# The keys' x comes transposed, its root mean squares are taken in the first stage, its tiles are modulated in eight blocks, and the sampled rows' product stands at the front of both key and value stages

## The chip, the cores and the metric

The kernel runs as one program on 8 cores of one Trainium2 chip, each core on its own share of the rows; nothing passes between cores. The metric is the device time of the slowest core in microseconds (us). A core has TensorE (PE, matrix products and transposes), VectorE (DVE), ScalarE (ACT), GpSimd (POOL) and SyncE (SP), and 16 DMA engines. Every engine works through its own list of instructions in order: an instruction that waits for a semaphore holds up all that stand behind it on that engine, and this holds for the transfers that SP issues too.

## The reference

One decoder layer: x (2048 prompt rows of 1024, and 8 x 4 sampled rows) is normalized, modulated, and multiplied by w_in; two causal attentions follow, whose gated outputs are merged.

```python
h = _rms(x) * (1 + scale[:, None, :]) + shift[:, None, :]   # _rms: x * rsqrt(mean(x*x) + EPS), by rows
z = h @ w_in          # q_a k_a v_a gate_a q_b k_b v_b f_b gate_b m_a m_b
k_a = _rms(k_a.reshape(B, T, 2, H_A, DH_A)) * g_k_a         # and so q_a, q_b, k_b, by heads of 64
o_a = _diff_attn(...)          # two softmax maps and their difference, with ALiBi
o_b = _forgetting_attn(...)    # softmax with the cumulated log forget gate
y = (sigmoid(m_a) * ((rms(o_a)*g*silu(gate_a)) @ w_out_a) + sigmoid(m_b) * ((o_b*silu(gate_b)) @ w_out_b)) @ w_o
return x + gate_res[:, None, :] * y, ...    # and all keys, values and logf
```

Every product is made in three terms (`split_product`): each float32 factor is split into a rounded high part and the low rest, and high·high, high·low and low·high are added up in PSUM.

## The kernel before

A core owns 256 prompt rows and 4 sampled rows, for which it makes queries, gates and outputs; keys and values it makes for all 2048 rows. Six stages follow each other, each a block with its own program per engine and a barrier at its end: own rows (0 to about 190 us), keys and values a (`keys_and_values(k, 0)`, 192 to 443), attention a (443 to 537), keys and values b (`keys_and_values(k, 1)`, 537 to 781), attention b with the sampled rows' attention, and the merge (781 to 1009).

**Own rows** (`own_rows`). w_in passes through in 64 pieces of 128 x 512 (256 KB), numbered x = 0 to 63, eight (KD) to a chunk of 512 columns: two chunks of queries, six of gates. SP loads piece x into a ring of 20 places once VectorE is done with piece x - 20 (`load_w`, L472 to L477). ScalarE writes its high part (`w_high`, L520), VectorE its low part (`w_low`, L525). The gates are made in 24 blocks b of 128 columns, four to a chunk: TensorE makes the 24 matmuls of block b into one of two PSUM places; ScalarE takes its sigmoid (L574, and L577 from block 8 on); POOL stores it (L511). Ahead of the sigmoid of block b, ScalarE and VectorE split pieces 24 + 2b and 25 + 2b, which block 4(b//4) + 4 and its three followers need: TensorE waits for a whole chunk at its first block. Between pieces 55 and 57 SP issues the four stores of the queries' parts (L484, L485, 1024 KB each).

**Keys and values** (`keys_and_values`), 16 tiles j of 128 rows. The eight weight pieces of 128 x 1024 (or 1032) pass through a ring of five and are split at the start of the stage. Per tile, the class `Rows` does this: SP loads the rows (`load`, 512 KB in runs of 4 KB); ScalarE squares and sums (`squares`, L228); VectorE takes the mean (L236), POOL the root (L243), VectorE scales the rows (L249); TensorE transposes them in 8 blocks (`turn`, L257); VectorE multiplies by 1 + scale (L267, 128 x 1024), POOL adds shift (L274), ScalarE writes the high part (L279), VectorE the low part (L285). TensorE then makes 24 matmuls for the keys (into `kv_k`), turns the normalized heads of the tile before (class `Heads`, L371), and makes the 24 (stage b: 48 narrower) matmuls for the values (`kv_v`). ScalarE and VectorE empty both and split them. The 4 sampled rows' products (`sampled_product`, L198 and L199) come behind the last tile. In stage a eight small products for the residual gate are strewn in.

## Time and profile before

| | us |
|---|---|
| median of 3 runs | 1013.72 (1008.42 to 1060.8) |
| the profiled execution | 1010.63 |
| span of its slowest core (core 1), which the profile shows | 1008.8 |
| spans of the eight cores | 989.2 to 1008.8 |
| TensorE busy | 827.5 (82%) |
| TensorE weight loads busy | 678.4 (67%) |
| VectorE, ScalarE, GpSimd busy | 537.0, 391.4, 282.7 |
| HBM traffic over the span | 130 GB/s |

A timeline gives start and length of an instruction, or of a run of like ones (x8), and in brackets how long the engine was idle before it and what released it. A group gives the busy time, the mean of one in ns, and the idle time before. A window row gives per engine the busy us, then the clock that TensorE was granted as a share of full speed (PEclk: 1.00 is 2.4 GHz, 0.50 is 1.2), the busy share of the DMA engines and their rate. Busy times of matmuls overlap, since they are pipelined; what a matmul costs is read from starts.

### The profile page before, as it was taken

The page shows a single profiled execution, that of the slowest core. Times are in us where ns is not written, and L with a number is a line of the kernel's source. Part 1 is how long each engine was busy: PE and PEld are TensorE (multiplying, and loading weights), DVE is VectorE, ACT ScalarE, POOL GpSimd, SP SyncE. Part 2 cuts the span into 40 slices and gives each one's busy share as a digit, 9 for nine tenths or more (in the row PEclk, how much of TensorE's full clock was granted, in tenths as well). Part 3 has the DMA queues.
Part 4 walks back from the last instruction along what each step waited for, and adds up shares of the span by engine and source line. Part 5 has one row for each costly group of instructions (what it writes and reads, how often), then busy time and mean ns, then how long its engine had stood idle before and what let it go on. Part 6 is the DMA issues. An engine that isn't in the chain of part 4 may idle for free. (4 is left out here: it accounts for less than half of the span.)

```text
span 1008.8 us, 12383 instructions; the slowest of 8 cores (989.2 to 1008.8 us)
## 1 busy us (share of the span) xinstructions
PE 827.5 (82%) x4739; PEld 678.4 (67%) x4739; DVE 537.0 (53%) x855; ACT 391.4 (39%) x669; POOL 282.7 (28%) x224
## 2 busy tenths in 40 slices
PE   2588789469999999957774999999996487759798
PEld 0256789448877788825663999999994265644498
DVE  0376534065445465428876555555543367764664
ACT  1154434144233434225545334444422355544031
POOL 0122111154233354310003443443332345510100
PEclk9698889769999999977976999999998588997699
DMA  8883594353233422149434122222210886624541
GB/s 229 257 251 107 134 218 127 107 191 110 66 130 99 143 89 68 47 112 240 153 84 146 47 92 89 90 89 89 69 48 29 237 208 220 231 69 153 160 177 44
DMA packets 77075, 132.29 MB, mean 131 GB/s; under 512 B 6964, under 2 KB 49476, under 8 KB 74328
## 3 DMA queue, kind: packets, MB, share of 16 engines
q1 hardware_dynamic: 52664, 112.84, 37.3%
q10 hardware_dynamic: 21792, 11.24, 4.2%
q0 software_dynamic: 2560, 7.41, 2.2%
q8 instruction: 38, 0.62, 0.3%
q14 instruction: 21, 0.17, 0.1%
HBM read 104.03 MB, written 27.44 MB: 130 GB/s over the span
## 5 line engine op out<-in xcount | busy, mean ns | idle before, releaser
L190 PE MATMUL kv_v<-kv_w_hi,kv_h_hi 128*128 128x512 f32 (+2 forms) x384 | 126.3, 329 | 1.1 <-DVE kv_v_row L959 0.9
L190 PE MATMUL kv_v<-kv_w_hi,kv_h_lo 128*128 128x512 f32 (+2 forms) x384 | 123.6, 322 | 0.0
L190 PE MATMUL kv_v<-kv_w_lo,kv_h_hi 128*128 128x512 f32 (+2 forms) x384 | 123.3, 321 | 0.0
L190 PE MATMUL kv_k<-kv_w_hi,kv_h_hi 128*128 128x512 f32 x256 | 105.8, 413 | 11.0 <-DVE kv_h_lo L285 6.5
L190 PE MATMUL kv_k<-kv_w_hi,kv_h_lo 128*128 128x512 f32 x256 | 102.3, 399 | 0.0
L190 PE MATMUL kv_k<-kv_w_lo,kv_h_hi 128*128 128x512 f32 x256 | 102.3, 399 | 0.0
L340 POOL TENSOR_TENSOR kvk_rstd<-kvk_rstd,keep_neg_half 128x8 f32<-128x8 f32 (+1 forms) x34 | 56.0, 1646 | 134.1 <-DVE kvk_rstd L335 134.1
L274 POOL TENSOR_TENSOR kvx_hf<-kvx_hf,keep_modT 128x1024 f32<-128x1024 f32 x32 | 61.9, 1933 | 93.3 <-DVE kvx_hf L267 93.3
L285 DVE TENSOR_TENSOR kv_h_lo<-kvx_hf,kv_h_hi 128x1024 fp32r<-128x1024 f32 x32 | 39.2, 1225 | 90.9 <-ACT kv_h_hi L279 90.9
L190 PEld LDWEIGHTS kv_v<-kv_w_hi,kv_h_hi 128*128 128x128 f32 x384 | 72.9, 190 | 7.7 <-DVE kv_v_row L959 2.3
L897 ACT ACTIVATE kv_v_row<-kv_v 128x512 fp32r<-128x512 f32 x32 | 19.1, 598 | 150.8 <-PE kv_v L190 109.9
L190 PEld LDWEIGHTS kv_v<-kv_w_hi,kv_h_lo 128*128 128x128 f32 x384 | 72.7, 189 | 5.8
L190 PEld LDWEIGHTS kv_v<-kv_w_lo,kv_h_hi 128*128 128x128 f32 x384 | 72.9, 190 | 5.3
L279 ACT ACTIVATE kv_h_hi<-kvx_hf 128x1024 fp32r<-128x1024 f32 x32 | 33.9, 1059 | 93.2 <-POOL kvx_hf L274 93.2
L190 PE MATMUL own_g<-own_h_hi,own_w_hi 128*128 128x260 f32 x192 | 58.5, 305 | 12.6 <-ACT own_out L577 5.4
L190 PEld LDWEIGHTS kv_k<-kv_w_hi,kv_h_hi 128*128 128x128 f32 x256 | 49.0, 192 | 23.3 <-DVE kv_h_lo L285 7.3
L959 DVE TENSOR_TENSOR kv_v_row<-kv_v,kv_v_row 128x512 fp32r<-128x512 f32 x32 | 22.1, 691 | 79.7 <-ACT kv_v_out L902 79.6
L525 DVE TENSOR_TENSOR own_w_lo<-own_raw,own_w_hi 128x512 fp32r<-128x512 f32 x64 | 44.4, 739 | 27.6 <-ACT own_w_hi L520 26.8
L190 PE MATMUL own_g<-own_h_lo,own_w_hi 128*128 128x260 f32 x192 | 57.5, 300 | 0.0
L190 PE MATMUL own_g<-own_h_hi,own_w_lo 128*128 128x260 f32 x192 | 57.2, 298 | 0.0
L190 PEld LDWEIGHTS kv_k<-kv_w_hi,kv_h_lo 128*128 128x128 f32 x256 | 49.1, 192 | 11.8
L257 PE MATMUL kvx_x_turned<-keep_ident,kvx_x 128*128 128x128 f32 x256 | 37.3, 293 | 23.7 <-DVE kvx_x L249 20.9
(299 smaller groups left out, 1980.0 us busy)
## 6 DMA issues: line engine op xcount, KB each, us to landing
own_raw<-in_w_in SPq DMA_DIRECT2D x64, 256.0 KB, 9.0
kvx_x<-in_x_keys SPq DMA_DIRECT2D x32, 512.0 KB, 4.4
scratch_values<-kv_v_row SPq DMA_DIRECT2D x32, 512.0 KB, 2.9
own_raw<-in_w_ada SPq DMA_DIRECT2D x8, 1024.0 KB, 11.3
attb_f_row<-scratch_f_rows SPq DMA_DIRECT2D x8, 1024.0 KB, 7.7
attb_v<-scratch_values ACTq DMA_DIRECT2D x6, 1024.0 KB
weights_raw<-in_w_in SPq DMA_DIRECT2D x8, 516.0 KB, 6.5
weights_raw<-in_w_in SPq DMA_DIRECT2D x8, 512.0 KB, 9.5
```

The lines of the kernel that those rows point to most:

```text
L190: ins = k.nc.tensor.matmul(out, left(lp, kt), right(rp, kt), start=first and n == 0, stop=last and n == len(terms) - 1, skip_group_check=True)
L257: last = self.k.nc.tensor.transpose(self.turned_ps[:, kt, 0:pn], self.x[0:pn, n % 2, kt * P:(kt + 1) * P], self.k.ident[0:pn, 0:pn])
L274: self.k.nc.gpsimd.tensor_tensor(h, h, shift, ALU.add).then_inc(self.S["shifted"], 1)
L279: self.k.nc.scalar.activation(self.places(n)[HI], self.hf[:, :, 0:pn], ACT.Copy).then_inc(self.S["high_done"], 1)
L285: self.k.nc.vector.tensor_tensor(lo, self.hf[:, :, 0:pn], hi.bitcast(F32), ALU.subtract).then_inc(self.S["low_done"], 1)
L340: self.k.nc.gpsimd.tensor_tensor(self.rstd[0:pn, :], self.rstd[0:pn, :], self.k.neg_half[0:pn, :], ALU.pow).then_inc(self.S["rstd_done"], 1)
L525: nc.vector.tensor_tensor(w[c % 2][LO][:, kt, :], raw[:, x % RAW, :], w[c % 2][HI][:, kt, :].bitcast(F32), ALU.subtract).then_inc(S["w_low ...
L897: a.activation(v_part[HI], v_like, ACT.Copy).then_inc(S["v_high"], 1)
L959: v.tensor_tensor(v_part[LO], v_like, v_part[HI].bitcast(F32), ALU.subtract).then_inc(S["v_low"], 1)
```

## The change

1. **Roots in the first stage.** Own rows now also loads the 16 tiles of x_keys (512 KB each) into the two places of `R.x` (`load_key_rows(j)`, behind pieces x = 33, 35, ... 63, so j = 0 to 15); ScalarE squares and sums tile j in block b = 6 + j (`key_squares`). One mean, one power, one transpose and one copy make a row of 128 roots per tile, which is stored to DRAM (`root_rows`).
2. **x transposed.** The host also hands x over transposed (`xT_keys`, 1024 x 2048). The key stages load a tile as [128, 8, 128], in runs of 512 bytes, and its 128 roots broadcast to all partitions, into three places. `Rows` and its transposes are gone from them.
3. **Modulation in eight blocks.** VectorE multiplies block by block x · (1 + scale) · root (`rooted`), ScalarE adds shift and rounds (`h_high`), VectorE makes the low part (`h_low`), 128 x 128 each.
4. **Sampled rows first.** While the weights arrive, TensorE makes for each piece kt the sampled rows' keys and values and tile 0's keys and values together, into PSUM places of their own. The last tiles' order is rearranged; the stores have semaphores by buffer.

```diff
@@ own_rows, SP
+            def load_key_rows(j):
+
+                n = j + 3
+                if j < 2:
+                    sp.wait_ge(R.S["turned"], n - 1)
+                else:
+                    sp.wait_ge(S["key_squared"], j - 1)
+                sp.dma_start(R.x[:, n % 2, :], t["x_keys"][j * P:(j + 1) * P]).then_inc(R.x_in[n % 2], 16)
+
             for x in range(FIRST, NCH * KD):
                 if x in STORES_AT:
                     store_queries(STORES_AT.index(x))
                 load_w(x)
+                if x > 4 * KD and x % 2 == 1:
+                    load_key_rows((x - 4 * KD) // 2)
+            sp.wait_ge(S["key_roots_done"], 1)
+            sp.dma_start(k.root_rows, key_roots[:]).then_inc(S["key_roots_stored"], 16)
+            sp.wait_ge(S["key_roots_stored"], 16)
@@ own_rows, POOL
             for b in range(NBLK):
+                if b == NBLK - 1:
+                    pool.wait_ge(S["key_mean"], 1)
+                    nc.gpsimd.tensor_tensor(key_ss[:], key_ss[:], k.neg_half[:], ALU.pow).then_inc(S["key_rooted"], 1)
                 pool.wait_ge(S["gate_done"] if b < NG else S["sig_done"], b + 1)
                 pool.dma_start(k.gates[b], out[:, b % OUTS, :]).then_inc(out_in[b % OUTS], 16)
@@ own_rows, ScalarE
+            def key_squares(j):
+                n = j + 3
+                act.wait_ge(R.x_in[n % 2], 16 * (n // 2 + 1))
+                act.wait_ge(*((S["key_squared"], j) if j else (R.S["squared"], 3)))
+                nc.scalar.activation(R.junk[:], R.x[:, n % 2, :], ACT.Square, accum_out=key_ss[:, j:j + 1]).then_inc(S["key_squared"], 1)
+
             for b in range(NBLK):
                 for x in w_steps(2 + b // 4, b % 4, 4):
                     w_high(act, x)
+                if 6 <= b < 6 + TILES:
+                    key_squares(b - 6)
...
+            act.wait_ge(S["keys_turned"], 1)
+            nc.scalar.activation(key_roots[:], R.turned_ps[0:TILES, 0, :], ACT.Copy).then_inc(S["key_roots_done"], 1)
@@ keys_and_values, SP
+                def load_x(j):
+
+                    if j >= XR:
+                        sp.wait_ge(S["h_low"], KD * (j - XR + 1))
+                    cols = slice(j * P, (j + 1) * P)
+                    sp.dma_start(x[:, j % XR, :, :], t["xT_keys"].rearrange("(a p) n -> p a n", p=P)[:, :, cols]).then_inc(x_in[j % XR], 16)
+                    sp.dma_start(root_row[:, j % XR, :], k.root_rows[j:j + 1, :].to_broadcast([P, P])).then_inc(x_in[j % XR], 16)
...
+                load_x(0)
                 for kt in range(RAW if r else 0, KD):
                     load_w(kt)
+                    if kt == (RAW if r else 1):
+                        load_x(1)
+                load_x(2)
@@ keys_and_values, ScalarE
+                def h_high(j):
+
+                    act.wait_ge(S["rooted"], j + 1)
+                    if j >= 2:
+                        act.wait_ge(S["v_done"], j - 1)
+                        act.wait_ge(H.S["done"], j)
+                    for kt in range(KD):
+                        a.activation(h[j % 2][HI][:, kt, :], x[:, j % XR, kt, :], ACT.Identity, bias=k.modT[:, kt, 0:1]).then_inc(S["h_high"], 1)
@@ keys_and_values, VectorE
+                def rooted(j):
+
+                    dve.wait_ge(x_in[j % XR], 32 * (j // XR + 1))
+                    for kt in range(KD):
+                        part = x[:, j % XR, kt, :]
+                        last = v.scalar_tensor_tensor(part, part, k.modT[:, KD + kt, 0:1], root_row[:, j % XR, :], ALU.mult, ALU.mult)
+                    last.then_inc(S["rooted"], 1)
+
+                def h_low(j):
+                    for kt in range(KD):
+                        dve.wait_ge(S["h_high"], KD * j + kt + 1)
+                        v.scalar_tensor_tensor(h[j % 2][LO][:, kt, :], x[:, j % XR, kt, :], k.modT[:, kt, 0:1],
+                                               h[j % 2][HI][:, kt, :].bitcast(F32), ALU.add, ALU.subtract).then_inc(S["h_low"], 1)
@@ keys_and_values, TensorE
+                left = lambda part, kt: h[0][part][:, kt, :]
+                for kt in range(KD):
+                    await_low(pe, kt)
+                    ks = sampled_step(k, ks_ps[0:PAIR, :], w_keys, kt)
+                    for out, c0, c1 in vs_pieces:
+                        vs = sampled_step(k, out[0:PAIR], lambda part, kt: w[part][:, kt, c0:c1], kt)
+                    if kt == KD - 1:
+                        ks.then_inc(H.S["done"], 1)
+                        vs.then_inc(S["vs_done"], 1)
+                    pe.wait_ge(S["h_low"], kt + 1)
+                    first, final = kt == 0, kt == KD - 1
+                    last = split_product(k, k_ps[:, 0, :], left, w_keys, [kt], first, final)
+                    if final:
+                        last.then_inc(H.S["done"], 1)
+                    for out, c0, c1 in v_pieces:
+                        last = split_product(k, out, left, lambda part, kt: w[part][:, kt, c0:c1], [kt], first, final)
+                    if final:
+                        last.then_inc(S["v_done"], 1)
```

How SP's transfers stand in own rows. Before, from the ninth group of loads on (`own_raw` is the ring of w_in, `own_q_high` and `own_q_low` the queries' parts):

```order
L477 DMA own_raw<-in_w_in 128x512 [waits own_w_low] x36
L484 DMA scratch_q_high<-own_q_high 128x2048 [waits ownq_low_done]
L485 DMA scratch_q_low<-own_q_low 128x2048
L477 DMA own_raw<-in_w_in 128x512 [waits own_w_low]
L484 DMA scratch_q_high<-own_q_high 128x2048 [waits ownq_low_done]
L485 DMA scratch_q_low<-own_q_low 128x2048
L477 DMA own_raw<-in_w_in 128x512 [waits own_w_low] x7
```

Now, from the same place (`ownx_x` is `R.x`; 14 loads are pieces 20 to 33):

```order
L478 DMA own_raw<-in_w_in 128x512 [waits own_w_low] x14
L495 DMA ownx_x<-in_x_keys 128x1024 [waits ownx_turned]
L478 DMA own_raw<-in_w_in 128x512 [waits own_w_low] x2
L495 DMA ownx_x<-in_x_keys 128x1024 [waits ownx_turned]
L478 DMA own_raw<-in_w_in 128x512 [waits own_w_low] x2
L495 DMA ownx_x<-in_x_keys 128x1024 [waits own_key_squared]
L478 DMA own_raw<-in_w_in 128x512 [waits own_w_low] x2
L495 DMA ownx_x<-in_x_keys 128x1024 [waits own_key_squared]
```

A load of key rows stands behind every second load of w_in; the first two wait for `ownx_turned`, the others for `own_key_squared`, the count of tiles that ScalarE has squared, and the loads of w_in stand behind them.

ScalarE in own rows before, from the pieces split in block 5 on (L520 splits, L574 is the sigmoid):

```order
L520 ACTIVATE own_w_hi<-own_raw 128x512 x2
L574 ACTIVATE own_sig<-own_g 128x260
L520 ACTIVATE own_w_hi<-own_raw 128x512 x2
L574 ACTIVATE own_sig<-own_g 128x260
L520 ACTIVATE own_w_hi<-own_raw 128x512 x2
L574 ACTIVATE own_sig<-own_g 128x260
```

and now (L538 splits, L589 squares a tile of key rows, L600 is the sigmoid):

```order
L538 ACTIVATE own_w_hi<-own_raw 128x512 x2
L600 ACTIVATE own_sig<-own_g 128x260
L538 ACTIVATE own_w_hi<-own_raw 128x512 x2
L589 ACTIVATE ownx_junk,own_key_ss<-ownx_x 128x1024
L600 ACTIVATE own_sig<-own_g 128x260
L538 ACTIVATE own_w_hi<-own_raw 128x512 x2
L589 ACTIVATE ownx_junk,own_key_ss<-ownx_x 128x1024
L600 ACTIVATE own_sig<-own_g 128x260
L538 ACTIVATE own_w_hi<-own_raw 128x512 x2
```

In each block from 6 to 21 one squaring stands between the two splits and the sigmoid.

VectorE in the key stages, one tile before (`kvx_hf` is the modulated x, `kv_h_lo` its low part):

```order
L959 TENSOR_TENSOR kv_v_row<-kv_v,kv_v_row 128x512
L267 TENSOR_TENSOR kvx_hf<-kvx_x_turned,keep_modT 128x1024
L236 TENSOR_SCALAR kvx_rstd<-kvx_ss 128x1
L285 TENSOR_TENSOR kv_h_lo<-kvx_hf,kv_h_hi 128x1024
L249 TENSOR_SCALAR kvx_x<-kvx_x,kvx_rstd 128x1024
L333 TENSOR_REDUCE kvk_ss<-weights_raw 128x8
L335 TENSOR_SCALAR kvk_rstd<-kvk_ss 128x8
L965 SCALAR_TENSOR_TENSOR key_keys<-kvk_heads_turned,keep_gains,key_keys 64x8x128
L353 TENSOR_TENSOR weights_raw<-weights_raw,kvk_rstd 128x1024
```

and now (`kv_x` is the transposed x, `kv_root_row` the broadcast roots):

```order
L1026 TENSOR_TENSOR kv_v_row<-kv_v,kv_v_row 128x512
L1021 SCALAR_TENSOR_TENSOR kv_h_lo<-kv_x,keep_modT,kv_h_hi 128x128 x8
L1015 SCALAR_TENSOR_TENSOR kv_x<-kv_x,keep_modT,kv_root_row 128x128 x8
L333 TENSOR_REDUCE kvk_ss<-weights_raw 128x8
L335 TENSOR_SCALAR kvk_rstd<-kvk_ss 128x8
L1032 SCALAR_TENSOR_TENSOR key_keys<-kvk_heads_turned,keep_gains,key_keys 64x8x128
L353 TENSOR_TENSOR weights_raw<-weights_raw,kvk_rstd 128x1024
```

Three operations of 1024 columns and one small one have become sixteen of 128.

## Rows read from the trace of the kernel before

**Rows 1.** Windows: first stage, then both key stages; columns in its first line.

```profile
core 1: us, PE busy (x) PEld busy (x) DVE busy (x) ACT busy (x) POOL busy (x), PEclk, DMA share, GB/s
128.00:187.00 59.00, 53.23 (x413) 52.43 (x411) 17.67 (x28) 20.37 (x44) 9.17 (x17) 0.94 0.61 151
208.00:430.00 222.00, 216.38 (x1066) 172.16 (x1067) 115.09 (x144) 82.43 (x124) 91.04 (x64) 0.98 0.31 100
553.00:761.00 208.00, 208.00 (x1385) 189.81 (x1385) 111.08 (x138) 80.88 (x138) 84.53 (x63) 0.99 0.23 74
```

**Rows 2.** Timeline of TensorE in the first key stage: start, length, instruction (us).

```profile
start us, us, engine line op out<-in xcount [idle before <-releaser]
309.84 1.09 PE L257 MATMUL kvx_x_turned<-keep_ident,kvx_x 128*128 128x128 f32 x8
310.69 0.47 PE L190 MATMUL kv_k<-kv_w_hi,kv_h_hi 128*128 128x512 f32 x1
```

**Rows 3.** Timelines of TensorE and SyncE at the edges of both key stages.

```profile
228.67 1.04 PE L257 MATMUL kvx_x_turned<-keep_ident,kvx_x 128*128 128x128 f32 x8
...
430.10 0.39 PE L198 MATMUL kv_k<-kv_w_hi,keep_hs_pair 128*36 128x512 f32 x1
...
442.85 0.61 SPq L1096 DMA_DIRECT2D qry_high<-scratch_q_high  x1
...
565.74 1.04 PE L257 MATMUL kvx_x_turned<-keep_ident,kvx_x 128*128 128x128 f32 x8
...
760.79 0.39 PE L198 MATMUL kv_k<-kv_w_hi,keep_hs_pair 128*36 128x512 f32 x1
...
780.74 0.36 SPq L1389 DMA_DIRECT2D attb_e<-in_dist  x1
```

**Rows 4.** Waits of SyncE's queue, 60 to 187 us: total us, times, longest.

```profile
SPq L477 <- DVE own_w_lo L525: 67.2, 34, 13.1
```

**Rows 5.** Timeline of ScalarE in the first stage: start us, us, instruction.

```profile
125.95 1.15 ACT L520 ACTIVATE own_w_hi<-own_raw 128x512 fp32r<-128x512 f32 x2
186.65 0.39 ACT L577 ACTIVATE own_out<-own_g 128x260 f32<-128x260 f32 x1 [2.51 <-PE own_g L190]
```

**Rows 6.** Groups of ScalarE: busy us, mean ns, idle us before.

```profile
L520 ACT ACTIVATE own_w_hi<-own_raw 128x512 fp32r<-128x512 f32 x64 | 36.6, 631 | 16.9 <-DMA own_raw<-in_w_in 13.6 <-PE ownq_heads_turned L368 3.3
L228 ACT ACTIVATE kvx_junk<-kvx_x 128x1024 bf16<-128x1024 f32 x32 | 33.5, 1046 | 17.2 <-DMA kvx_x<-in_x_keys 17.1
L538 ACT ACTIVATE own_q_high<-ownq_heads_turned,keep_gains 128x128 fp32r<-128x128 f32 x32 | 8.7, 391 | 5.4 <-PE ownq_heads_turned L371 5.4
L228 ACT ACTIVATION_READ_ACCUMULATOR kvx_junk<-kvx_x 128x1 f32 x32 | 6.0, 186 | 0.0
```

**Rows 7.** The 32 loads of x_keys, us from issue to landing.

```profile
DMA to landing us min/median/max: 3.4/4.4/8.2
```

**Rows 8.** Loads of w_in, 75 to 100 us, issue to landing.

```profile
DMA to landing us min/median/max: 2.7/3.3/3.6
```

**Rows 9.** SyncE: the first store of queries, the loads behind the last.

```profile
125.41 0.43 SPq L484 DMA_DIRECT2D scratch_q_high<-own_q_high  x1
130.23 12.42 SPq L477 DMA_DIRECT2D own_raw<-in_w_in  x7
```

**Rows 10.** The load of w_in issued at 130.23 us: issue to landing.

```profile
DMA to landing us min/median/max: 27.9/27.9/27.9
```

**Rows 11.** Groups of VectorE, in the same columns.

```profile
L285 DVE TENSOR_TENSOR kv_h_lo<-kvx_hf,kv_h_hi 128x1024 fp32r<-128x1024 f32 x32 | 39.2, 1225 | 90.9 <-ACT kv_h_hi L279 90.9
L267 DVE TENSOR_TENSOR kvx_hf<-kvx_x_turned,keep_modT 128x1024 f32<-128x1024 f32 x32 | 38.8, 1214 | 0.7 <-PE kvx_x_turned L257 0.7
L249 DVE TENSOR_SCALAR kvx_x<-kvx_x,kvx_rstd 128x1024 f32<-128x1024 f32 x32 | 23.9, 748 | 2.7 <-POOL kvx_rstd L243 2.7
L593 DVE SCALAR_TENSOR_TENSOR own_q_low<-ownq_heads_turned,keep_gains,own_q_high 128x128 fp32r<-128x128 f32 x32 | 8.6, 343 | 10.4 <-ACT own_q_high L538 10.4
```

**Rows 12.** Loads of 1024 KB in runs of 512 bytes, issued by ScalarE.

```profile
DMA to landing us min/median/max: 6.1/6.5/7.0
```

More of the change, by code:

```diff
@@ L849, in _ @@
                     sp.dma_start(k.f_rows.rearrange("h (t p) -> (h t) p", p=P), rows_f).then_inc(S["rows_stored"], 16)
-                stores(LAST)
+                stores(TILES)
                 if r:
@@ L1032, in _ @@
+                keys_low(LAST)
             @block.tensor
             def _(pe):
[L1034 to L1047 removed]
+                w_keys = lambda part, kt: w[part][:, kt, 0:W]
@@ L1050, in products @@
                     last.then_inc(S["v_done"], 1)
-                R.turn(pe, 0)
-                for j in range(TILES):
-                    if j + 1 < TILES:
-                        R.turn(pe, j + 1)
-                    products(j)
+                left = lambda part, kt: h[0][part][:, kt, :]
[16 more added lines that the diff above has]
+                        last.then_inc(S["v_done"], 1)
+                keys_product(1)
+                pe.wait_ge(S["v_joined"], 2 if r else 1)
+                H.turn(pe, 0)
+                values_product(1)
+                H.turn(pe, 1)
+                for j in range(2, LAST):
+                    keys_product(j)
+                    H.turn(pe, j)
+                    values_product(j)
                     if j in GATE_USE:
```

283 lines of the change are left out of this document (142 added, 141 removed).

## The prediction

> **What bounds the kernel now.** I read the busy times by stage first. In both key and value stages TensorE has no gap: 216.4 of 222 us and 208.0 of 208 us busy, at a granted clock of 0.98 and 0.99, with DMA at 0.31 and 0.23 of its time and VectorE at about half [rows 1]. What is taken from TensorE there comes off the time one for one. The first stage is different. In its last 59 us TensorE is busy for 53.2 and DMA for 0.61 [rows 1], and SP, which loads w_in, waits 34 times, 67.2 us in all, for VectorE to give a ring place back [rows 4]: the loads run a whole ring of 20 pieces ahead, ScalarE never waits for one in steady state, and a block of gates costs 2.51 + 0.39 = 2.9 us [rows 5]. So this stage lives on loads issued early. The change takes TensorE work out of the key stages and puts waits into SP's list in the first.
>
> **The key stages: what is saved.**
> - *Transposes of x.* Eight of them take from 309.84 to 310.69, 0.85 us [rows 2]. Between the end of tile 0's and of tile 15's values there are 14 such groups per stage: 2 x 14 x 0.85 = **23.8 us** gone, if nothing else becomes late. A tile now takes (430.10 - 228.67)/15 = 13.4 us in stage a and 13.0 in b [rows 3]; it would take 12.6 and 12.2.
> - *Cover for that.* VectorE uses 111.1/16 = 6.9 us per tile [rows 1]; it loses 1.225 + 1.214 + 0.748 = 3.2 and gains sixteen operations of 128 columns. No such operation of SBUF operands is in the trace; the nearest is 343 ns [rows 11], so 5.5 us, and 9.2 in all, under 12.2. ScalarE loses one operation of 1024 columns and the squaring, gains eight of at most 0.39 us [rows 6]; POOL only loses. A tile's x is asked for two tiles ahead, 24 us; 1024 KB in runs of 512 bytes land in 6.5 [rows 12], so 512 KB and its small row of roots are far from late. If one of the sixteen cost 0.6 us, a tile would need 3.7 + 9.6 = 13.3 us of VectorE and 32 x 0.9 = 29 us would be lost again; at 343 ns nothing is. I take 0.
> - *Ends.* Behind tile 15's values stage a needs 442.85 - 430.10 = 12.75 us, stage b 19.95 [rows 3], for the sampled products and their norm. At the front these hide partly in the weights' arrival. What is left in a is emptying the last values and storing them: about 2 us and at most one 4.4 us transfer [rows 7], so 6.8 us are saved. In b the forget gates' chain stays and lies beside the last keys' product: 9.5 saved (bounds 3 and 13).
> - *Fronts.* Tile 0's products and the sampled ones (80 of 512 columns, at (12.6 - 0.85)/48 = 0.245 us each 20 us) now follow the weights piece by piece. In a they should end near 225 where tile 0 ended at 228.67 [rows 3]: 3.5 saved. In b they carry the same extra work, and `h_high(0)` stands ahead of the later weights' splits on ScalarE: 4 lost. Behind them each stage waits some 1.5 us for the sampled rows' norm, ahead of which TensorE may not turn: 3 lost. Together -3.5 us, between -12 and +6.
>
> Key stages: 23.8 + 6.8 + 9.5 - 3.5 = **36.6 us less** (25 to 48).
>
> **The first stage: what is lost.** Behind pieces 33, 35, ... 63 SP now issues a load of key rows. For j = 2 on it waits for `key_squared` >= j - 1, that is, for the squaring of tile j - 2, which ScalarE does in block j + 4. Behind that wait stand pieces 34 + 2j and 35 + 2j, and these are exactly what ScalarE splits first in block j + 5. The prefetch of 20 pieces shrinks to nothing, and a ring of waits closes: squaring (block b) -> SP issues key rows and two pieces -> they land -> ScalarE splits both -> squaring (block b + 1). It holds for pieces 38 to 63, blocks 7 to 19, thirteen rounds.
>
> One round: 512 KB of key rows land 4.4 us after issue [rows 7]; the two pieces of 256 KB stand behind them in the same queue. A piece alone needs 3.3 us where 512 KB need 4.4 [rows 7, 8], so 256 KB more are about 1.1 us, and the second piece lands 4.4 + 2 x 1.1 = 6.6 us after the first issue. Then 0.63 us for its split and 1.05 + 0.19 for the squaring [rows 6]: **8.5 us** with the hops. The least: all three are issued in 0.8 us and the last lands as if alone in 2.7 [rows 8]: 0.8 + 2.7 + 1.9 = 5.4, say 5.5. The most: the second piece as late as the slowest load of 512 KB, 8.2 [rows 7], behind an issue 0.4 later: 10.5. I take 8.5, since both medians come from a DMA load like this one's (1024 KB per 8.5 us is 123 GB/s, and the window of rows 7 stands at 74 to 100 [rows 1]).
>
> The Trainium skill, page "DMA: Bandwidth & Descriptors", section "Anatomy of one DMA", fits a transfer at 2.0 us and bytes at 436 GB/s (measured on the GpSimd path). By it the 1024 KB of a round would land in 4.4 us and a round be 6.8; the row for 512 KB, 4.4 where the fit says 3.2, speaks against it; the sum below would then be some 20 us smaller.
>
> One round is longer. In block 16 pieces 56 and 57 stand behind the key rows and the four stores of queries (4096 KB). Before, the first store was issued at 125.41 and piece 57, issued at 130.23, landed 27.9 later: 32.7 us [rows 9, 10], with about 1 MB of gates and pieces in the queues that will not be there. I take 28 + 1.9 = **30 us** (24 to 35).
>
> The clock of it: block 6's pieces are split until 125.95 + 1.15 [rows 5], so tile 0 is squared at 128.35 (before that nothing changes). Twelve rounds at 8.5 and one of 30 end at 260.4. Chunk 7 is then split, and TensorE makes blocks 20 to 23: 3 x 2.9 and about 4.1 for the first, since it comes in at a low clock: 273.2. Before, they ended when the last sigmoid began, at 186.65 [rows 5]. TensorE's blocks 7 to 19 fit between at any clock, and it will be idle for two thirds of that time. Mean, power, transpose, copy and store of the roots follow the last block beside its gate's store: 0, at most 3. First stage: 273.2 - 186.65 = **86.5 us more** (44 to 115 at the bounds). The 8 MB of key rows are not what it costs.
>
> **Sum.** The profiled execution took 1010.63 us: 1010.6 + 86.5 - 36.6 = 1060.5. The median before, 1013.72, lies 3 us above that execution; I put the median after at **1062**.
>
> **Rivals.**
> - *Short rounds.* Everything in the first stage at its lower end (5.5 us, 24 us): 12 x 5.5 + 24 = 90 instead of 132, so +44.5, and with the key stages' saving 1018.5. For it: DMA is nearly idle in the ring. Against: the medians of rows 7 and 8 were measured at such a load too. Within 2%.
> - *The loads get away (the other sign).* If SP were late in its list, so that the squarings it asks for were already done, pieces would be loaded ahead as now; the first stage would cost 16 x 1.24 us of ScalarE, which idles 39 of 59 us [rows 1], and 8 MB of DMA in its slack, perhaps 10 us with the queries' stores: 1010.6 + 10 - 36.6 = 984. It decides if SP reaches the wait for tile j after block j + 4. Against: SP's longest activity is waiting for VectorE, 67.2 us [rows 4]; it is early, and squaring cannot be ahead of it, because key rows j come from the same list.
> - *Long rounds or slow tiles.* Rounds of 10.5 and a store round of 35 give +115 and 1089; or the key stages lose: VectorE becomes the bound if a block operation costs over (12.2 - 3.7)/16 = 0.53 us. At 0.6 the 29 us above come back: 1062 + 29 = 1091. For it: nothing in the trace shows such an operation from SBUF. Against: 343 ns for the same shape. The Trainium skill, "VectorE: DVE Perf Modes", section "The TRN2 errata — SBUF-src ops pay a fixed extra latency per instruction", says that small tiles pay it each and advises 512 elements or more; by that rule sixteen small operations are worse than three large.
>
> **From cases to numbers.** The ring of waits with rounds of 7 to 10: 0.74, times 1040 to 1085. Short rounds: 0.12, around 1018. Loads get away: 0.06, 984. Long rounds or slow tiles: 0.08, 1089 to 1091. The range 1028 to 1090 leaves out about 2 in 10. Under 2% can hardly be told from no change in this kernel. Faster by over 2% (under 993) only if the loads get away: 0.06. Within 2% (to 1034): short rounds, 0.12. Slower by more: 0.82.
>
> **What the profile will show.** In the first stage ScalarE's splits idle for a transfer of w_in, once per block from block 7 on, some 5 us each, and SP's longest wait is for ScalarE's squaring; squarings stand about 8.5 us apart, one pair about 30; TensorE's last block there ends near 273; its clock falls between. In the key stages heads are turned every 12.6 and 12.2 us without idle time, no transposes of x, and VectorE is busy 9 of 12 us. If SP's waits are short and squarings come every 3 to 4 us, the forecast falls in its main step; if VectorE releases the keys' product in every tile, the saving does.

## The result, and the profile of the changed kernel

The changed kernel takes **1059.2 us** (median of 4 executions, 1057.27 to 1059.56); on the same chip the kernel before took 1011.1. The ratio is 1.046, with a 95% interval of 1.042 to 1.050: slower by 4 to 5%. Ratios leave out slow executions, of which the kernel before has one here, 1060.8 us; medians keep them. The profiled execution of the changed kernel took 1057.27 us, with a span of 1055.5 us; that of before had 1008.8. The difference to be explained is 46.7 us.

SyncE's first issue in each stage cuts both spans into the same five pieces:

| piece | before, us | after, us | difference |
|---|---|---|---|
| first stage, up to the first load of x | 192.04 | 267.00 | +75.0 |
| first key stage (a) | 250.8 | 239.3 | -11.5 |
| attention a | 94.1 | 92.9 | -1.2 |
| second key stage (b) | 243.8 | 232.5 | -11.3 |
| the rest | 228.1 | 223.8 | -4.3 |

The last line holds no changed code. Over the kernels below that have the same code there, this piece takes 222 to 233 us, so its 4 us are the spread between runs. The key stages have such a spread too: over the runs below that leave stage a as the changed kernel has it, it takes 238.5 to 242.1 us.

**The first stage is a ring of waits.** SyncE's waits of the changed kernel, 60 to 290 us (total us, times, longest), and beneath them ScalarE's for the weights, 100 to 290 us:

```profile
SPq L495 <- ACT ownx_junk L589: 142.6, 14, 45.6
SPq L478 <- DVE own_w_lo L543: 17.4, 8, 5.7
```

```profile
ACT own_w_hi L538 <- DMA own_raw<-in_w_in: 85.3, 25, 13.3
```

Against [rows 4], where SP waited 67.2 us for VectorE to give places in its ring of pieces back, this wait has shrunk to 17.4, and SP now stands 142.6 us in front of fourteen loads of key rows until ScalarE has squared; the longest of these waits, 45.6 us, is the first one, when pieces loaded ahead are still being used; the ring closes behind it. ScalarE in turn waits 85.3 us for pieces of w_in, which come from SP. Two rounds of it, from the timeline of ScalarE, VectorE and SP (start us, length, instruction, idle time before it):

```profile
146.32 1.04 ACT L589 ACTIVATE ownx_junk<-ownx_x 128x1024 bf16<-128x1024 f32 x1
147.27 0.18 ACT L589 ACTIVATION_READ_ACCUMULATOR ownx_junk<-ownx_x 128x1 f32 x1
147.48 0.33 SPq L495 DMA_DIRECT2D ownx_x<-in_x_keys  x1
147.85 0.90 SPq L478 DMA_DIRECT2D own_raw<-in_w_in  x2
152.32 0.63 ACT L538 ACTIVATE own_w_hi<-own_raw 128x512 fp32r<-128x512 f32 x1 [4.60 <-DMA own_raw<-in_w_in]
153.29 0.63 ACT L538 ACTIVATE own_w_hi<-own_raw 128x512 fp32r<-128x512 f32 x1 [0.34 <-DMA own_raw<-in_w_in]
153.83 1.04 ACT L589 ACTIVATE ownx_junk<-ownx_x 128x1024 bf16<-128x1024 f32 x1
154.99 0.33 SPq L495 DMA_DIRECT2D ownx_x<-in_x_keys  x1
```

Follow it in time: the squaring ends at 147.45; 0.03 us later SP issues the next key rows and then two pieces of w_in; the first of these is split 4.5 us after that issue began and the second 5.4, the squaring follows at once, and SP goes on. From 126.55 to 245.79 the squarings stand 11.0, 8.7, 7.5, 7.8, 7.6, 7.8, 7.2, 8.4, 7.3, 21.3, 7.7, 7.5 and 9.2 us apart; the 21.3 is the round with the queries' stores. In the windows of the stage (us, busy time and count of PE, PEld, DVE, ACT, POOL, then clock, DMA share, GB/s) everything is idle for much of the time, TensorE for half of the first window, where it was busy for 53.2 of 59 us before [rows 1]; its granted clock is 0.64 to 0.80 of full speed, between its two levels of 1.2 and 2.4 GHz, against 0.94:

```profile
127.00:201.00 74.00, 36.28 (x226) 34.86 (x225) 13.69 (x21) 23.68 (x46) 4.86 (x9) 0.75 0.52 146
201.00:222.00 21.00, 7.47 (x48) 7.27 (x48) 1.23 (x2) 2.31 (x6) 0.54 (x1) 0.66 0.82 256
222.00:246.00 24.00, 10.18 (x48) 9.71 (x48) 3.70 (x7) 7.26 (x16) 1.62 (x3) 0.64 0.48 148
246.00:261.00 15.00, 14.21 (x96) 14.01 (x96) 0.78 (x2) 4.53 (x11) 3.92 (x5) 0.80 0.24 70
```

The last sigmoid comes at 260.90 us; in [rows 5] it came at 186.65. The Trainium skill, "DMA: Bandwidth & Descriptors", section "Anatomy of one DMA — SWDGE (gpsimd) path", says why a load cannot overtake such a wait: "any semaphore wait happens on the issuing sequencer before dispatch". The trace agrees: all fourteen waits stand on SP's queue, and the issue of the pieces behind a wait begins within 0.8 us of its end, except in the round with the stores, which stand ahead of them, and behind the last wait, where no piece is left.

**The key stages: a new wait takes part of the saving.** Groups of the page (busy us, mean ns, idle us before them and who ended it):

```profile
L190 PE MATMUL kv_v<-kv_w_hi,kv_h_hi 128*128 128x512 f32 (+2 forms) x384 | 126.2, 329 | 11.8 <-DVE kv_v_row L1026 11.8
L190 PE MATMUL kv_k<-kv_w_hi,kv_h_hi 128*128 128x512 f32 x256 | 102.8, 402 | 8.7 <-DVE kv_h_lo L1021 8.7
L1015 DVE SCALAR_TENSOR_TENSOR kv_x<-kv_x,keep_modT,kv_root_row 128x128 f32<-128x128 f32 x256 | 69.9, 347 | 24.0 <-DMA kv_root_row<-scratch_root_rows 23.8
L1021 DVE SCALAR_TENSOR_TENSOR kv_h_lo<-kv_x,keep_modT,kv_h_hi 128x128 fp32r<-128x128 f32 x256 | 79.0, 382 | 0.0
```

TensorE, which was released by the values' split for 0.9 us of stage a before, waits 11.8 us for it now, 9.2 of them at seven places of stage a and 2.6 at two places of stage b. (The 8.7 us at the keys' product are one wait, at the front of stage b.) This is one place, with what stands around it:

```profile
342.24 0.33 SPq L897 DMA_DIRECT2D weights_raw<-in_w_ada  x1
342.62 0.43 SPq L387 DMA_DIRECT2D out_k_a<-weights_raw  x1
343.09 0.42 SPq L869 DMA_DIRECT2D scratch_values<-kv_v_row  x1
...
348.65 0.60 ACT L951 ACTIVATE kv_v_row<-kv_v 128x512 fp32r<-128x512 f32 x1 [11.30 <-DMA scratch_values<-kv_v_row]
...
349.75 0.69 DVE L1026 TENSOR_TENSOR kv_v_row<-kv_v,kv_v_row 128x512 fp32r<-128x512 f32 x1 [8.91 <-ACT kv_v_out L954]
...
350.55 0.19 PEld L190 LDWEIGHTS kv_v<-kv_w_hi,kv_h_hi 128*128 128x128 f32 x1 [2.04 <-issue]
350.58 0.47 PE L190 MATMUL kv_v<-kv_w_hi,kv_h_hi 128*128 128x512 f32 x1 [1.83 <-DVE kv_v_row L1026]
```

Read upwards from the end: TensorE may write the next values when VectorE has split the last ones; VectorE waits for ScalarE; ScalarE for the store of the values before these; and that store stood in SP's list behind the load of a w_ada piece (line 897), which had to wait for a gate product. SP waits for these products 68.3 us in all at six loads; before it was 76.9, also at six, so the order is not new, but the tile around it has become shorter. A tile with such a load takes 14.0 to 14.7 us, 14.2 mostly, one without 11.9; before they took mostly 13.9 and 12.9.

### The profile page after: what moved, and what is told of

It reads as the page before. It is cut to its first block and busy times, and to the rows that moved or that the text cites. A ratio compares the mean times of both kernels' runs of the same rounds, so it can differ in the third digit from the quotient of the medians.

```text
span 1055.5 us, 12367 instructions; the slowest of 8 cores (1039.5 to 1055.5 us)
## 1 busy us (share of the span) xinstructions
PE 804.3 (76%) x4484; PEld 658.1 (62%) x4484; DVE 579.5 (55%) x1240; ACT 416.7 (39%) x862; POOL 207.1 (20%) x161
## 5 line engine op out<-in xcount | busy, mean ns | idle before, releaser
L190 PE MATMUL kv_v<-kv_w_hi,kv_h_hi 128*128 128x512 f32 (+2 forms) x384 | 126.2, 329 | 11.8 <-DVE kv_v_row L1026 11.8
L190 PE MATMUL own_g<-own_h_hi,own_w_hi 128*128 128x260 f32 x192 | 65.4, 341 | 72.9 <-DVE own_w_lo L543 42.3
L190 PE MATMUL kv_k<-kv_w_hi,kv_h_hi 128*128 128x512 f32 x256 | 102.8, 402 | 8.7 <-DVE kv_h_lo L1021 8.7
L190 PEld LDWEIGHTS own_g<-own_h_hi,own_w_hi 128*128 128x128 f32 x192 | 45.7, 238 | 75.7 <-DVE own_w_lo L543 43.7
L1015 DVE SCALAR_TENSOR_TENSOR kv_x<-kv_x,keep_modT,kv_root_row 128x128 f32<-128x128 f32 x256 | 69.9, 347 | 24.0 <-DMA kv_root_row<-scratch_root_rows 23.8
L943 ACT ACTIVATE kv_h_hi<-kv_x,keep_modT 128x128 fp32r<-128x128 f32 x256 | 78.0, 386 | 8.9 <-DVE kv_x L1015 8.9
L538 ACT ACTIVATE own_w_hi<-own_raw 128x512 fp32r<-128x512 f32 x64 | 38.0, 634 | 104.3 <-DMA own_raw<-in_w_in 101.0
L1021 DVE SCALAR_TENSOR_TENSOR kv_h_lo<-kv_x,keep_modT,kv_h_hi 128x128 fp32r<-128x128 f32 x256 | 79.0, 382 | 0.0
L190 PE MATMUL own_g<-own_h_lo,own_w_hi 128*128 128x260 f32 x192 | 63.3, 330 | 0.0
L190 PE MATMUL own_g<-own_h_hi,own_w_lo 128*128 128x260 f32 x192 | 62.7, 326 | 0.0
L190 PEld LDWEIGHTS kv_k<-kv_w_hi,kv_h_lo 128*128 128x128 f32 x256 | 48.4, 189 | 11.2
## 6 DMA issues: line engine op xcount, KB each, us to landing
own_raw<-in_w_ada SPq DMA_DIRECT2D x8, 1024.0 KB, 11.6
```

Of the source, the lines that this page charges most:

```text
L190: ins = k.nc.tensor.matmul(out, left(lp, kt), right(rp, kt), start=first and n == 0, stop=last and n == len(terms) - 1, skip_group_check=True)
L538: nc.scalar.activation(w[c % 2][HI][:, kt, :], raw[:, x % RAW, :], ACT.Copy).then_inc(S["w_high"], 1)
L943: a.activation(h[j % 2][HI][:, kt, :], x[:, j % XR, kt, :], ACT.Identity, bias=k.modT[:, kt, 0:1]).then_inc(S["h_high"], 1)
L1015: last = v.scalar_tensor_tensor(part, part, k.modT[:, KD + kt, 0:1], root_row[:, j % XR, :], ALU.mult, ALU.mult)
L1021: v.scalar_tensor_tensor(h[j % 2][LO][:, kt, :], x[:, j % XR, kt, :], k.modT[:, kt, 0:1], h[j % 2][HI][:, kt, :].bitcast(F32), ALU.add, AL ...
```

## The experiments

Each run is compared with the kernel before on its own chip; ratios have a 95% interval. "Stage end" is the start of the last sigmoid in the first stage, "a" and "b" are the lengths of the key stages.

| kernel | time, us | ratio to before | stage end | a | b |
|---|---|---|---|---|---|
| changed kernel | 1059.2 | 1.046 (1.042 to 1.050) | 260.9 | 239.3 | 232.5 |
| rows from ScalarE's queue | 998.3 | 0.992 (0.989 to 0.996) | 200.0 | 238.5 | 232.6 |
| no loads of rows | 984.5 | 0.979 (0.973 to 0.986) | 183.8 | 242.1 | 230.8 |
| short loads of rows | 1040.9 | 1.033 (1.027 to 1.038) | 238.8 | 241.1 | 231.4 |
| three buffers | 1015.0 | 1.008 (1.005 to 1.011) | 218.6 | 238.6 | 232.9 |
| queries' stores from GpSimd | 1050.6 | 1.042 (1.035 to 1.049) | 250.8 | 238.6 | 232.6 |
| stores first | 1047.5 | 1.039 (1.033 to 1.045) | 258.4 | 229.8 | 233.2 |
| x's second tile later | 1058.8 | 1.050 (1.044 to 1.056) | 262.7 | 241.6 | 231.2 |
| before, one transpose of eight | 994.9 | 0.988 (0.985 to 0.992) | 185.5 | 239.7 | 233.5 |
| two edits | 994.4 | 0.986 (0.981 to 0.991) | 201.0 | 230.7 | 231.8 |
| all four edits | 993.6 | 0.985 (0.979 to 0.990) | 197.5 | 235.7 | 231.1 |
| three edits | 989.6 | 0.983 (0.979 to 0.988) | 198.0 | 232.8 | 231.3 |

### Key rows from another queue

```diff
-                if x > 4 * KD and x % 2 == 1:
-                    load_key_rows((x - 4 * KD) // 2)
...
+                act.dma_start(R.x[:, n % 2, :], t["x_keys"][j * P:(j + 1) * P]).then_inc(R.x_in[n % 2], 16)
...
                 nc.scalar.activation(R.junk[:], R.x[:, n % 2, :], ACT.Square, ...)
+                if j + 2 < TILES:
+                    load_key_rows(j + 2)
```

The first two tiles are asked for ahead of the blocks.

> The changed kernel, with one edit in its first stage: the loads of the sixteen blocks of key rows are issued from ScalarE's own DMA queue, each right behind the squaring that frees its buffer, and no longer from SP's list. The same bytes are loaded and the same squarings are done. Theory A (ring of waits: a key-row load in SP's list waits for a squaring and holds up the w_in pieces behind it): SP never waits for a squaring, the last sigmoid of the first stage falls from 260.9 us to 190 to 205, and the kernel takes about 1059.2 - 60 = 999 us, range 990 to 1010. Theory B (bandwidth: 8 MB more in the stage, at 155 GB/s on average 54 us more, whoever issues them): the stage still ends after 245 us and the kernel takes 1045 us or more. Theory C (ScalarE is held: its order, not SP's, makes the ring, since the splits stand behind a squaring that waits for its rows): the stage ends between 215 and 245 us, the kernel takes 1015 to 1045.

Measured: 998.3 us, the last sigmoid at 200.03. Theory A holds. SP's waits, 60 to 260 us, look like [rows 4] again:

```profile
SPq L478 <- DVE own_w_lo L533: 73.2, 34, 13.9
```

The same 8 MB are loaded, in a stage that is 61 us shorter: these 61 us hung on the place in SP's list, not on the bytes, which are the same. ScalarE was not the cost either, although the loads are now its own and it waits 23.4 us for them.

### No loads, and short loads

In the first the sixteen loads are gone, and with them SP's waits and the squarings' waits for rows; in the second each is `R.x[:, n % 2, 0:16]` from `x_keys[..., 0:16]`, with every wait in place.

> The changed kernel without the sixteen loads of key rows in the first stage (left out: the key rows' data; the squarings run on what already lies in the buffer, so the roots are not those of the keys). SP has no wait for a squaring. Every theory has the first stage back near its old end: 186.7 us before, plus sixteen squarings of 1.25 us on ScalarE if none is hidden (20 us) or 0 if all are, plus up to 6 us for turning and storing the roots. I expect the last sigmoid at 187 to 195 us and the kernel at 1059.2 - 69 = 990 us, range 983 to 997. What is left over the old end is the price of the squarings; the distance from this run to the changed kernel is the price of the loads and their waits together. If it stays above 1010, the stage was not held by the loads at all but by ScalarE's added work.

> The changed kernel, each load of key rows cut from 512 KB to 8 KB (64 bytes of each row; left out: the rest of the rows, so the roots are not those of the keys). SP's waits, its order and the ring of two buffers stay. Theory A (ring of waits): a round still holds a w_in landing, two splits, a squaring and the row load's landing; only the row load gets shorter, by an estimated 1.5 to 2.5 us of its 4.1. Twelve rounds of 8.2 become 6 to 6.7, the stage ends at 260.9 - 14 x 1.5 to 2.2 = 230 to 240 us, the kernel takes 1028 to 1040. Theory B (bandwidth): without the 8 MB the stage goes back to 187 to 195 us and the kernel takes 983 to 997.

Without the loads the last sigmoid comes at 183.82 us, 2.8 before that of the old kernel: sixteen squarings, mean, power, transpose and copy cost nothing that can be seen. So the changed kernel's 77 us over this run are loads and waits together, and the run with another queue shows what the loads cost outside SP's list: 200.0 - 183.8 = 16 us. That is not the bytes alone, since ScalarE waits 23.4 us for rows there, 11.5 of them in one wait beside the queries' stores, with the DMA engines busy all the time from 128 to 145 us.

With short loads the stage still ends at 238.8: 55 of the 77 us stay when the data go and the waits remain. The squarings from 133.70 to 185.93 are 6.5 us apart; a round lost 1.6 us. A load of key rows now lands in 1.7 us on the median where it took 4.1, and the pieces behind it in 3.6 where they took 5.0. The stage's end is in the range of theory A, the time 0.9 us above it, and theory B is out by over 40 us.

### Three buffers

```diff
-                else:
-                    sp.wait_ge(S["key_squared"], j - 1)
-                sp.dma_start(R.x[:, n % 2, :], ...).then_inc(R.x_in[n % 2], 16)
+                elif j >= 3:
+                    sp.wait_ge(S["key_squared"], j - 2)
+                sp.dma_start(key_slot(j), ...).then_inc(key_x_in[j % 3], 16)
```

> The changed kernel with three buffers for the key rows in place of two; the loads stay in SP's list, at the same places. With two, a key-row load stands right behind the w_in pieces of block b and waits for the squaring in block b-1, whose splits are just ahead of it: no w_in piece of the next block is on its way while a block works, and a round (8.2 us) holds a whole w_in landing. Theory A (the depth of the ring, not the queue, makes the round): with three the pieces of one more block are on their way, so two blocks share one round trip and a round falls to 8.2 / 2 = 4.1 to 5.5 us; twelve rounds give back 12 x (2.7 to 4.1) = 32 to 49, the last sigmoid comes at 212 to 229 us instead of 260.9, and the kernel takes 1010 to 1027 us. Theory B (the key rows' 512 KB stand ahead of the w_in pieces in one queue and set the round): 7 us or more a round, 1045 us or more.

Measured: 1015.0 us, stage end 218.6, both in the range of theory A. One buffer of 512 KB gives back 42 us of the stage. From the timeline of ScalarE's squarings:

```profile
135.48 1.04 ACT L594 ACTIVATE ownx_junk<-own_key_x 128x1024 bf16<-128x1024 f32 x1
...
167.13 1.04 ACT L594 ACTIVATE ownx_junk<-ownx_x 128x1024 bf16<-128x1024 f32 x1
190.00 1.04 ACT L594 ACTIVATE ownx_junk<-ownx_x 128x1024 bf16<-128x1024 f32 x1
```

The first two of these rows are seven rounds apart, 4.5 us each; with two buffers a round was 8.2. This is the strongest test of the mechanism, since the loads stay in SP's list at the same places and only the distance of the wait changes: one more block in flight nearly halves the round. The last two rows are the stores' round, 22.9 us, where it was 21.3 with two buffers.

### The queries' stores from GpSimd's queue

```diff
-                if x in STORES_AT:
-                    store_queries(STORES_AT.index(x))
...
+                if b in (16, 17):
+                    pool.wait_ge(Q.S["low_done"], 3 * (b - 16) + 3)
+                    pool.dma_start(k.q_high[b - 16], ...).then_inc(S["q_stored"], 16)
+                    pool.dma_start(k.q_low[b - 16], ...).then_inc(S["q_stored"], 16)
```

> The changed kernel, with the four stores of the queries (1 MB each) issued from GpSimd's queue at the blocks 16 and 17, no longer from SP's list; all else stays. In the changed kernel the round with these stores takes 21.3 us and the others 8.2 on the mean. Theory A (order: the w_in pieces wait in SP's queue behind the stores): with the stores in another queue the round falls to 10 to 13 us, the last sigmoid from 260.9 to 250 to 253, the kernel takes 1048 to 1051 us. Theory B (bandwidth: 4 MB at the 256 GB/s of that stretch are 16 us, and every transfer shares the same engines): the extra time stays, in one round or spread over several, and the kernel takes 1056 to 1062. I lean to B.

Measured: 1050.6, the stage end at 250.84, both in theory A's ranges, though I had leaned to B. But 3.0 of the 10.1 us stand ahead of the first squaring (123.51 against 126.55), where this edit changes nothing: they are spread between runs. The two blocks with the stores take 11.6 and 11.9 us, 7.1 more than two usual rounds; in the changed kernel the one round with all four took 21.3, 13.1 more than usual. So the edit removes about half of the extra time. What the other half is, the shared DMA engines or something else, no run separates; it is spread over two rounds, which theory B had allowed for, and so neither theory holds whole. In the changed kernel, then in this one, ScalarE's first split behind the stores:

```profile
202.56 1.59 SPq L478 DMA_DIRECT2D own_raw<-in_w_in  x1
...
214.76 0.63 ACT L538 ACTIVATE own_w_hi<-own_raw 128x512 fp32r<-128x512 f32 x1 [13.27 <-DMA own_raw<-in_w_in]
```

```profile
196.95 0.91 SPq L478 DMA_DIRECT2D own_raw<-in_w_in  x2
197.65 0.54 POOL L520 DMA_DIRECT2D scratch_q_high<-own_q_high  x1
198.18 0.53 POOL L521 DMA_DIRECT2D scratch_q_low<-own_q_low  x1
...
202.66 0.63 ACT L535 ACTIVATE own_w_hi<-own_raw 128x512 fp32r<-128x512 f32 x1 [5.84 <-DMA own_raw<-in_w_in]
206.45 0.63 ACT L535 ACTIVATE own_w_hi<-own_raw 128x512 fp32r<-128x512 f32 x1 [3.16 <-DMA own_raw<-in_w_in]
```

12.2 us from issue to split, against 5.7 for the first piece and 9.5 for the second. The Trainium skill, "DMA: Bandwidth & Descriptors", section "Queues, rings and completion order", states that each DMA engine takes turns between the queues that have work for it. The two traces fit this: with 2 MB of stores issued 0.7 us later in another queue both pieces come through in under 10 us, behind 2 MB in their own queue the first alone takes 12.2. The times alone, 1.042 against 1.046, overlap in their intervals; what is said here rests on the trace of the stage.

### Stores ahead of the w_ada load

```diff
+                    stores(j)
                     if j in GATE_LOAD:
...
-                    stores(j)
```

> The changed kernel, with one edit in the two key stages' SP list: the stores of a tile stand ahead of the load of a w_ada piece instead of behind it, so that the load's wait for the gate product no longer holds up the values' store. Theory A (the wait of about 1.5 us that TensorE shows at seven values' tiles of 9.2 us in all comes from the values' store being issued late): those seven waits go, a tile with gate product takes 12.7 us instead of 14.2, and the kernel gets 7 to 11 us shorter, 1048 to 1052. Theory B (the buffer is held by the store's own time or by the load of x ahead of it in SP's list, which waits for the splits): under 3 us, 1056 to 1060.

Measured: 1047.5, stage a 229.8 instead of 239.3. TensorE's waits at the values, stage a, 300 to 520 us (view of the tile kv_v):

```profile
  DVE kv_v_row L1026: 0.7, 1
```

In the changed kernel the same line reads 9.2 us at 7 places. A tile with a w_ada load takes 12.7 us. The time is 0.5 us below theory A's range; its ratio, 1.039 (1.033 to 1.045), overlaps with the changed kernel's 1.042 to 1.050, so it is the trace that decides: seven waits gone, and a stage 9.5 us shorter. This settles what the new wait cost stage a.

### x's second tile later

> The changed kernel, with the load of x's second tile and its roots in the first key stage put behind the fifth weight instead of the second, and its products with the roots behind the weights' splits on VectorE. Theory A (the front of that stage is held by the order of the landings: the first weight's split starts 13.1 us after the stage's first issue, before the change 9.5): the weights land earlier, the heads of the sampled rows are turned 39 to 41 us after the stage's first issue, not 43.1, and the kernel takes 1055 to 1057.5 us. Theory B (the bytes and their 512-byte runs set the end of the front, whatever the order): turned at 42 to 44, the kernel at 1058 to 1061. Theory C: x's second tile becomes the late one, the front gets 1 to 4 us longer, 1060 to 1064.

`load_x(1)` stands behind the fifth weight in place of the second, and `rooted(1)` behind the weights' splits. Measured: 1058.8, no difference that the times can tell. The median lies in theory B's range. Stage a is 241.6 us, 2.3 longer, which is within the spread of this stage. The trace shows what theory C describes: the sampled rows' heads are turned 44.4 us after the first issue, not 43.1. The third weight's split came 2 us earlier (17.3 us after the first issue, 19.3 before), but the products of x's second tile with its roots 12.4 us later (30.4 against 18.0), behind all splits on VectorE, and at the end of the front TensorE waited three times, where the changed kernel's TensorE waits 0.66 us once:

```profile
306.29 0.51 PE L190 MATMUL kv_k<-kv_w_hi,kv_h_hi 128*128 128x512 f32 x1 [1.11 <-DVE kv_h_lo L1021]
313.09 0.38 PE L368 MATMUL kvk_heads_turned<-keep_ident,weights_raw 4*128 4x4 f32 x4 [1.01 <-DVE weights_raw L351]
315.91 0.76 PE L190 MATMUL kv_v<-kv_w_hi,kv_h_hi 128*128 128x512 f32 x1 [2.45 <-DVE kv_v_row L1026]
```

Nothing speaks for the later place; that it costs time is likely from the trace and not shown by the times.

### One transpose of eight in the kernel before

> The kernel before the change, with one of the eight transposes of x in each of the tiles 2 to 15 of both key stages (left out: the other seven, so keys and values of these tiles are not the reference's). It prices the largest term of the prediction by itself. Theory A (TensorE's stream bounds the key stages, so what it loses is gained): 2 x 14 x 0.85 x 7/8 = 20.8 us, a kernel of 987 us, ratio 0.979, range 15 to 23 us. Theory B (only part of it: the values' store behind the wait for the gate product, which in the changed kernel made TensorE wait 9.2 us at seven tiles of the first key stage, turns up here too once the tiles are shorter): 10 to 15 us, all that is missing in the first key stage, 993 to 998. Theory C (VectorE bounds them): under 5 us.

In `turn` the loop over `kt` runs once for tiles 2 to 15. The times say 11.7 us less (8 to 16), theory B. The trace has the key stages 11.2 and 10.3 us shorter, 21.5 together, which looks like theory A. But 5.0 of the 11.2 lie ahead of the point where the first tile's heads are turned (43.1 us after the first issue before, 38.0 here), and only one of the shortened groups stands there. From that point to the last tile's heads it is 198.7 us before and 192.6 here in stage a, 192.3 and 182.6 in stage b: 6.1 and 9.7, 15.8 us together. Tiles with a w_ada load take 13.7 to 14.4 us, as long as before, and TensorE's wait at the values rose from 0.9 to 4.9 us in stage a. So seven of eight transposes are worth 12 to 16 us, and the difference to 20.8 is in the tiles with that load, as theory B said.

### The edits together

> The changed kernel with two edits together: the key rows loaded from ScalarE's queue, and in the key stages the stores of a tile ahead of the w_ada load. If the two gains have nothing to do with each other, they add: the ratios to the kernel before, 0.9923 for the first alone, and 1.039 against 1.0461 for the second, give 0.985, 993 us by the runs so far, range 989 to 997. If they overlap (the freed time is taken back at the attention stage or by the clock): 996 to 1000.

> All four edits: key rows from ScalarE's queue, stores ahead of the w_ada load, the queries' stores from GpSimd's queue, x's second tile later. The last two are expected to give 0 to 3 us and 0 to 3 us over the version with the first two alone: 988 to 994 us. It is slower than that version, 995 or more, if the queries' stores in another queue now delay the key rows or the late second tile of x holds the front.

> The changed kernel with three edits: key rows from ScalarE's queue, stores ahead of the w_ada load, and the queries' stores from GpSimd's queue; x's second tile stays where the changed kernel has it. From the version with all four edits (ratio 0.9847 to the kernel before, its first key stage 235.7 us long) and the one with two (0.9862, 230.7 us): the late second tile of x cost 235.7 - 230.7 = 5 us, and the first stage ended 2.6 us earlier with the queries' stores in GpSimd's queue. So 0.9862 x 1008 - 2.6 = 991.5 us, range 986 to 996, a ratio of 0.978 to 0.988. If the queries' stores do nothing: 994.

Rows from ScalarE's queue and stores first: 994.4, as added. All four: 993.6; stage a takes 235.7 us with the late second tile of x and 232.8 without it in the three edits (230.7 in the two). The three: **989.6 us, a ratio of 0.983 (0.979 to 0.988)**, 1.7% faster than the kernel before and 6% faster than the changed one. The intervals of two, three and four edits overlap, so the times do not tell whether the third and the fourth add anything.

## Why the prediction came out as it did

The forecast was 1062 us from a ring of waits, chance 0.74; the time is 1059.2, and the ring is there. But the sum came out well partly because two errors met: the first stage was put 11.5 us too high, the saving 13.8 us too high, and 5.5 us came from the stages that nobody touched. Its last step is not exact either: 1060.5 and the 3 us between median and profiled execution are 1063.6, not 1062.

- **The ring of waits: right.** SP's wait for `key_squared`, splits idle for w_in, the collapse of the prefetch, blocks 7 to 19: all in the trace, and confirmed from three sides (another queue, a third buffer, short loads).
- **An ordinary round: 8.5 predicted, 8.2 measured** on the mean of twelve (4 us too much in all). Ahead of the stores' round the key rows land in 4.1 us on the median, the pieces in 5.0. The 6.8 us round that followed from the Trainium skill's fit of one DMA ("DMA: Bandwidth & Descriptors", "Anatomy of one DMA — SWDGE (gpsimd) path") is too short here: no round took under 7.2. (With the prediction's own terms, 4.4 us and 1.9 of engine work, it would be 6.3.)
- **The stores' round: the term that was mis-sized.** 30 us predicted (24 to 35), 21.3 measured. It was taken from a landing of 27.9 us [rows 10], where seven pieces were issued in a row behind the stores [rows 9]. In the ring two pieces stand there. A landing from a fuller queue was used for one that is nearly empty, 8.7 us too much; that the fuller queue is the reason is argued, since no run varies it.
- **The bytes of key rows "are not what it costs": wrong in size.** Outside SP's list the loads still cost 16 us, waits for rows included. In the ring their bytes are worth 260.9 - 238.8 = 22 us, as the run with short loads shows.
- **VectorE's cover: right.** The new operations take 347 and 382 ns each in the rows (343 taken from [rows 11]), but eight of the first kind in a row take 2.19 us, 0.27 us each: they overlap. VectorE is busy 126.5 of 201 us in stage a and was never the bound. The Trainium skill, "VectorE: DVE Perf Modes", section "The TRN2 errata — SBUF-src ops pay a fixed extra latency per instruction", speaks against small tiles: at 0.27 us each, an estimate for both kinds, sixteen such operations are 4.4 us a tile, and the three large ones that went were 3.2 [rows 11]. The trace agrees with the rule (1.2 us for one operation of 1024 columns, 2.19 for eight of 128), and here there was room for the difference.
- **Transposes gone, 23.8 us: the mechanism right, the full gain not reached.** Undisturbed tiles take 11.9 and 12.7 us in stage a and 12.24 in b, where 12.6 and 12.2 were forecast. What the prediction said beside it, "if nothing else becomes late", was not followed up: it asked what VectorE and the loads of x do, not what the store of the values does, which is a wait in SP's list behind another wait. That is the step that failed in the saving. The new wait took 9.2 us in a and 2.6 in b, 11.8 in all where it was 0.9 in stage a before, and with the stores first stage a is 9.5 us shorter. That stage then saves 21.0 us, and its terms in the prediction give 11.9 + 6.8 + 3.5 - 1.5 = 20.7, but the agreement is partly luck. The front loses 1.2 us where 3.5 were to be gained (its end 37.9 us after the first issue, 36.6 before), and from there to the end of the last values it takes 185.9 us where it took 201.4: 15.5 saved, where 11.9 - 1.5 = 10.4 were forecast. An undisturbed tile became 1.0 to 1.2 us shorter in stage a and 0.8 in b, where 0.85 was forecast for both; why stage a gave more, no run shows. Of the missing 13.8 us 9.2 are stage a's and 4.6 stage b's.
- **Ends: right.** The last heads are turned at 500.42 and the next stage's first issue is at 506.32: 5.9 us behind the values, 12.75 before [rows 3], 6.8 saved. In b tile 15's keys are now the last product, behind its values. It ends when the forget gates' sums begin, at 820.90, and the next stage's first issue is at 831.67: 10.8 us, 19.95 before, 9.2 saved where 9.5 were forecast. Right too.
- **Fronts: b right, a wrong.** In b the first phase ends 33.2 us after the first issue, 28.8 before: 4.4 lost, 4 predicted. In a it ends at 37.6 where it was 36.6: 1 lost, 3.5 gain predicted. The timeline at the start of stage a shows what came late:

```profile
267.00 0.39 SPq L860 DMA_DIRECT2D kv_x<-in_xT_keys  x1
...
271.50 3.32 SPq L861 DMA_DIRECT2D kv_root_row<-scratch_root_rows  x1
...
277.26 2.19 DVE L1015 SCALAR_TENSOR_TENSOR kv_x<-kv_x,keep_modT,kv_root_row 128x128 f32<-128x128 f32 x8 [23.40 <-DMA kv_root_row<-scratch_root_rows]
280.09 1.06 ACT L934 ACTIVATE kv_w_hi<-weights_raw 128x1024 fp32r<-128x1024 f32 x1 [17.29 <-DMA weights_raw<-in_w_in]
```

SP needs 3.3 us to issue the second row of roots, 64 KB. The first tile with its roots is there 10.3 us after the first issue, the first weight 13.1; before, rows of x came after 4.4 and the weight after 9.5. Another order of the loads brought no gain (second tile later); that the 512-byte runs of transposed x take more of the DMA engines' time would fit, but no run here separates it.

## What to carry to other kernels

A load added to a queue's list brings its wait with it, and everything behind it in that list waits too: before placing it, write down what is behind it and whether the instruction that will release it needs one of those. If it does, a deep prefetch is gone, however many buffers it has, and the price is a full round trip per block. Another queue undoes most of it (the stage's end goes from 260.9 to 200.0), one more buffer over half (218.6; it was 186.65 before); and when a stage gets shorter per tile, look through the queue for a store that stands behind an unrelated wait, since it may be the next to be late.

## What the runs showed of the hardware

- Four stores of 1 MB cost the round 13.1 us when the loads of w_in were in the same queue, 7.1 us over two rounds when they came from GpSimd's queue.
- Eight VectorE operations of 128x128 from SBUF in a row take 2.19 us, 0.27 each, although each is recorded with 347 ns on the mean. A cover worked out from the recorded duration is too pessimistic by a fifth.
- A key-row load of 8 KB (64 bytes a row) in place of 512 KB landed in 1.7 us in place of 4.1, and shortened a round of 8.2 us by only 1.6: a ring that waits for landings keeps most of its length when the bytes of one of them go.
- The first stage's long idle stretches cost TensorE's clock as well (0.64 to 0.80 in the windows above, 0.94 before), but there TensorE is idle for half of each round even so; only the last four blocks, 2.9 us each at their end as before, follow the ring directly.
